# Expert rows selected on TensorE by one-hot products, and gate and up weights read in runs of 2 KB

**Profiler page.** The page is one execution under the profiler, slowest core; times in us unless marked ns, Lnnn a source line. Parts: engine busy times, 40 slices in busy tenths (PEclk is TensorE's granted clock), DMA queues, the critical chain, the costliest instruction groups (busy, mean ns, idle before and its releaser), DMA issues.

```text
span 3760.9 us, 51352 instructions
## 1 busy us (share of the span) xinstructions
PE 3465.7 (92%) x21663; PEld 2351.1 (63%) x21663; DVE 1478.2 (39%) x2488; ACT 571.3 (15%) x1091; POOL 487.8 (13%) x440
## 2 busy tenths in 40 slices
PE   8999999999999877777877759999999999999999
PEld 5887777775545432232322228744588888888888
DVE  4567677786413200000000024472133364554532
ACT  2223222222203000000000013201100010431000
POOL 1410110100000000000000000032000000465511
PEclk9999999999999999999999989999999999999999
DMA  4312111114043899999999986245333322223421
GB/s 120 80 52 60 53 54 51 53 52 149 24 150 156 350 421 422 422 422 421 420 420 420 419 297 155 83 109 118 91 112 112 112 68 90 79 90 122 152 103 73
DMA packets 322844, 672.81 MB, mean 179 GB/s; under 512 B 43276, under 2 KB 228022, under 8 KB 269781
## 3 DMA queue, kind: packets, MB, share of 16 engines
q1 hardware_dynamic: 313301, 635.31, 46.6%
q0 software_dynamic: 8768, 30.42, 2.2%
q10 hardware_dynamic: 576, 4.19, 0.3%
HBM read 639.58 MB, written 47.05 MB: 183 GB/s over the span
## 4 chain that ended last, share of the span: by engine, by line
PE 41%; SPq 23%; issue 1%; DMA 1%; DVE 1%; ACT 0%; POOLq 0%; POOL 0%; DVEq 0%; ACTq 0%
SPq L2211 23%; PE stream_bank L2800 20%; PE stream_bank L2705 7%; PE stream_bank L3466 5%; PE stream_bank L2703 2%; PE experts_run_bank L2257 1%; PE stream_bank L3266 1%; DMA whole_big<-in_expert_w_down 1%; PE stream_bank L3329 1%; PE stream_bank L3353 1%; PE experts_run_bank L2277 0%; PE stream_bank L2589 0%; PE stream_bank L3340 0%; ACT whole_big L2571 0%; PE stream_bank L3318 0%
## 5 line engine op out<-in xcount | busy, mean ns | idle before, releaser
L2800 PE MATMUL stream_bank<-whole_big 128*128 128x256 f32 x3584 | 782.8, 380 | 0.8 <-DVE whole_big L3937 0.6
L2800 PEld LDWEIGHTS stream_bank<-whole_big 128*128 128x128 f32 x3584 | 678.3, 190 | 97.4 <-issue 4.2
L2257 PE MATMUL experts_run_bank<-whole_big 128*64 128x512 f32 x2048 | 489.8, 625 | 170.8 <-DMA whole_big<-in_expert_w_gate 99.3
L332 PE MATMUL first_bank<-whole_big 128*128 128x256 f32 x2240 | 534.8, 388 | 0.0
L2257 PEld LDWEIGHTS experts_run_bank<-whole_big 128*64 128x64 f32 x2048 | 171.7, 143 | 487.4 <-issue 487.1
L332 PEld LDWEIGHTS first_bank<-whole_big 128*128 128x128 f32 x2240 | 412.2, 190 | 89.2 <-issue 30.1
L2851 DVE TENSOR_TENSOR whole_big<-stream_bank,whole_big 128x256 f32<-128x256 f32 x292 | 119.3, 421 | 423.7 <-PE stream_bank L2800 423.5
L2705 PE MATMUL stream_bank<-whole_big 128*128 128x512 f32 x640 | 278.8, 594 | 0.0
L2322 DVE TENSOR_TENSOR whole_big<-whole_big,experts_run_bank 128x512 f32<-128x512 f32 x16 | 11.0, 688 | 643.6 <-PE experts_run_bank L2257 643.6
L2277 PE MATMUL experts_run_bank<-whole_big 128*64 128x512 f32 x1024 | 229.9, 596 | 35.1 <-DMA whole_big<-in_expert_w_down 22.7
L2705 PEld LDWEIGHTS stream_bank<-whole_big 128*128 128x128 f32 x640 | 120.2, 190 | 145.5 <-issue 145.0
(11 more groups left out here) (483 smaller groups left out, 3672.1 us busy)
## 6 DMA issues: line engine op xcount, KB each, us to landing
whole_big<-in_expert_w_gate SPq DMA_DIRECT2D x128, 1024.0 KB, 27.5
whole_big<-in_expert_w_up SPq DMA_DIRECT2D x128, 1024.0 KB, 29.8
whole_big<-in_expert_w_down SPq DMA_DIRECT2D x128, 1024.0 KB, 26.7
whole_big<-in_w_in SPq DMA_DIRECT2D x110, 1024.0 KB, 5.9
whole_big<-in_w_out SPq DMA_DIRECT2D x16, 1024.0 KB, 7.4
whole_big<-in_w_out SPq DMA_DIRECT2D x8, 2048.0 KB, 12.8
gates_two<-whole_big SPq DMA_DIRECT2D x40, 256.0 KB, 8.1
whole_big<-gates_two POOLq DMA_DIRECT2D x40, 256.0 KB, 3.1
```

Source lines behind the costliest of these rows:

```text
L332: mm = pe.matmul(self.place(m), weights[:, k, :], left[:, k, :], start=(k == 0), stop=(k == 7))
L2257: mm = pe.matmul(bank[self.half(h), :], self.x_T[:, PARTS * q + k, self.half(h)], self.ring[slot][:, k, :], start=(q == 0 and k == 0), sto ...
L2800: mm = pe.matmul(self.place[m % 3], weights[:, k, :], left[:, k, :], start=(k == 0), stop=(k == self.k - 1))
```

**Old kernel.**

| | before |
|---|---|
| median of 3 runs | 3763.72 us (3763.69 to 3767.05) |
| the profiled execution's own time | 3762.64 us |
| its span | 3760.9 us |
| PE busy | 3465.7 us (92%) |
| PE weight load busy | 2351.1 us (63%) |
| DVE busy | 1478.2 us (39%) |
| granted TensorE clock, mean | 0.981 |
| DMA | 672.81 MB, mean 179 GB/s |

**Reference program.**

```python
def hierarchical_moe(h, rg_w, rg_b, re_w, re_b, w_gate, w_up, w_down):
    ...
    x_pad = jnp.concatenate([xt, jnp.zeros((1, D), xt.dtype)], axis=0)
    xb = x_pad[slot_tok].reshape(n_blocks, MOE_BLOCK, D)
    def expert_block(args):
        xblk, e = args
        hid = jax.nn.silu(xblk @ w_gate[e]) * (xblk @ w_up[e])
        return hid @ w_down[e]
    ...
def first_block(...):
    ...
    v = rms_norm(h, norm_ffn[l])
    h = h + hierarchical_moe(v, ...)
    return rms_norm(h, norm_final)
```

**Patch.** For all pairs but the first, the gather and the transposes are replaced on PE. VectorE makes a one-hot matrix of four blocks of 128 tokens by 128 slots for the pair, scaled by each token's inverse root (`mark`), and PE multiplies each block of 128 columns of the four row tiles with it (`select`), which gives the rows of the pair transposed in PSUM. The blocks of columns are now contiguous, where the transposes took every fourth column; so the weights of gate and up are laid on the partitions to match, in four runs of 2 KB for each partition instead of one of 8 KB. The down weights are read as before. The gain comes from a tile that is already in SBUF. The first pair and the overflow pass still gather and transpose.

```diff
--- before.py
+++ after.py
@@ -1778,6 +1778,7 @@
 PAIRS = E // 2
 OVER = 15
 SKIP = 1 << 20
+PAIR_STEP = 4096
 PARTS = 4
 RING = 16
 CHUNK = PARTS * T
@@ -1804,7 +1805,7 @@
         self.grp, self.pen, self.open = take(TT), take(NG), take(E)
         self.eid, self.half_i, self.pair, self.odd = take(TT, 2), take(2).bitcast(I32), take(TT, 2), take(TT, 2)
         self.hot, self.both, self.hot_rank = take(TT, 2, E), take(TT, E), take(2, E)
-        self.rank, self.spot = take(TT, 2), take(TT, 2)
+        self.rank, self.spot, self.code = take(TT, 2), take(TT, 2), take(TT, 2)
         self.slots_from = small.at
         self.slot_hot, self.pair_hot = take(2, 2, P), take(2, 2, PAIRS)
         self.stat, self.var, self.inv = take(TT, 4), take(TT), take(TT)
@@ -1832,7 +1833,6 @@
         for first, n, key in ((0, NG, "group"), (EG, E, "expert")):
             sp.dma_start(self.w[:, :, first:first + n], self.a[f"router_{key}_w"][0].rearrange("(k p) g -> p k g", p=P)).then_inc(sem["w_in"], 16)
             sp.dma_start(self.bias[:, first:first + n], self.a[f"router_{key}_b"].broadcast_to([P, n])).then_inc(sem["w_in"], 16)
-        sp.dma_start(self.expert.gain[:, :, :], self.a["norm_ffn"][0].rearrange("(q p k) -> p q k", q=4, k=PARTS)).then_inc(sem["w_in"], 16)
         for c in range(EARLY):
             self.expert.load(sp, c % 2, c, c, None)
 
@@ -2040,6 +2040,8 @@
             do(stt(out=self.spot[:, t, :], in0=self.odd[:, t, :], scalar=1024.0, in1=self.rank[:, t, :], op0=ALU.mult, op1=ALU.add))
             tt(self.slot_hot[:, t % 2, :, :], self.place_no.unsqueeze(1).broadcast_to([P, 2, P]),
                self.spot[:, t, :].unsqueeze(2).broadcast_to([P, 2, P]), ALU.is_equal).then_inc(sem["spread_ready"], 1)
+            do(stt(out=self.code[:, t, :], in0=self.pair[:, t, :], scalar=float(PAIR_STEP), in1=self.spot[:, t, :],
+                   op0=ALU.mult, op1=ALU.add))
 
         def gate():
             gates, wide = self.gates, lambda x, n: x.broadcast_to([P, TT, n])
@@ -2054,7 +2056,7 @@
             do(tt(gates[:, :, 0:1], self.gsum[:, :, :], self.esum[:, :, :], ALU.mult))
             do(tt(gates[:, :, 1:2], gates[:, :, 0:1], self.egap[:, :, :], ALU.mult))
 
-        dve.wait_ge(sem["w_in"], 80)
+        dve.wait_ge(sem["w_in"], 64)
         dve.wait_ge(sem["zeroed"], 2)
         tt(self.w[:, :, :], self.w[:, :, :], self.gain.unsqueeze(2).broadcast_to([P, KD, NL]), ALU.mult).then_inc(sem["weighed"], 1)
         for i in range(16):
@@ -2179,8 +2181,11 @@
                      for i in list(range(RING // 2, RING)) + list(range(RING // 2))]
         region = Region(big[:, MIX_AT:RING_AT])
         self.x_T, self.silu, self.hidden, self.hidden_T = region.take(KD, P), region.take(T), region.take(T), region.take(KF, P)
+        hot_at = region.at
         region.at = KD * T // 2
         self.x, self.y = region.take(D), region.take(D)
+        self.hot = big[:, MIX_AT + hot_at:MIX_AT + hot_at + TT * P].rearrange("p (t s) -> p t s", t=TT)
+        assert hot_at + TT * P <= KD * T // 2
         self.arrived = [s.sem(f"arrived{i}") for i in range(RING)]
         self.used = [s.sem(f"used{i}") for i in range(RING // halves)]
         (self.gathered, self.scattered, self.turned, self.x_ready, self.silu_ready, self.hidden_ready, self.hid_turned,
@@ -2207,7 +2212,7 @@
             view = self.a_in["expert_w_down"][0, e].rearrange("(p k) c -> p k c", k=KF)[:, q, :].rearrange("p (k c) -> p k c", k=PARTS)
         else:
             view = self.a_in["expert_w_gate" if which == 0 else "expert_w_up"][0, e, q * T:(q + 1) * T, :].rearrange(
-                "(p k) c -> p k c", k=PARTS)
+                "(k p) c -> p k c", k=PARTS)
         sp.dma_start(self.ring[slot][:, :, :], view).then_inc(self.arrived[slot], 16)
 
 
@@ -2236,10 +2241,40 @@
         for q in range(4):
             if q >= 2:
                 pe.wait_ge(self.x_ready, 4 * n + q - 1)
-            rows = self.x[:, q * T:(q + 1) * T].rearrange("s (p k) -> s k p", k=PARTS)
+            rows = self.x[:, q * T:(q + 1) * T].rearrange("s (k p) -> s k p", k=PARTS)
             for k in range(PARTS):
                 mm = pe.transpose(self.x_bank[q % 2][:, k * P:(k + 1) * P], rows[:, k, :], self.ident[:, :])
             mm.then_inc(self.turned, 1)
+
+    def select(self, pe, n, rows):
+
+        pe.wait_ge(self.hot_made, n)
+        for q in range(4):
+            if q >= 2:
+                pe.wait_ge(self.x_ready, 4 * n + q - 1)
+            for k in range(PARTS):
+                for t in range(TT):
+                    block = rows[:, t, q * T:(q + 1) * T].rearrange("s (k p) -> s k p", k=PARTS)
+                    mm = pe.matmul(self.x_bank[q % 2][:, k * P:(k + 1) * P], block[:, k, :], self.hot[:, t, :],
+                                   start=(t == 0), stop=(t == TT - 1))
+            mm.then_inc(self.turned, 1)
+
+    def mark(self, dve, n, middle):
+
+        code, place, inv = middle.code, middle.place_no, middle.inv
+        done = 6 * n - 6
+        dve.wait_ge(self.turned, 4 * n)
+        dve.tensor_scalar(code[:, :, :], code[:, :, :], float(PAIR_STEP), None, ALU.subtract).then_inc(self.hot_step, 1)
+        dve.wait_ge(self.hot_step, done + 1)
+        dve.tensor_tensor(self.hot[:, :, :], place.unsqueeze(1).broadcast_to([P, TT, P]),
+                          code[:, :, 0:1].broadcast_to([P, TT, P]), ALU.is_equal).then_inc(self.hot_step, 1)
+        dve.wait_ge(self.hot_step, done + 2)
+        for t in range(TT):
+            dve.scalar_tensor_tensor(out=self.hot[:, t, :], in0=place, scalar=code[:, t, 1:2], in1=self.hot[:, t, :],
+                                     op0=ALU.is_equal, op1=ALU.add).then_inc(self.hot_step, 1)
+        dve.wait_ge(self.hot_step, done + 6)
+        dve.tensor_tensor(self.hot[:, :, :], self.hot[:, :, :], inv.unsqueeze(2).broadcast_to([P, TT, P]),
+                          ALU.mult).then_inc(self.hot_made, 1)
 
     def half(self, h):
         return slice(h * HALF, (h + 1) * HALF)
@@ -2361,6 +2396,7 @@
         o.use_banks(bank)
         free, done = s.sem("free"), s.sem("done")
         run = Overflow(s, bank[3])
+        x.hot_made, x.hot_step = s.sem("hot_made"), s.sem("hot_step")
         turns = PAIRS // 2
 
         def place(i, b):
@@ -2406,9 +2442,6 @@
                 def turn(i, last):
                     for b in range(2):
                         n = 2 * i + b
-                        if not (last and b):
-                            pool.wait_ge(x.turned, 4 * n + 4)
-                            x.gather(pool, bass.ds(n + 1, 1), n + 1)
                         x.scatter(pool, bass.ds(n, 1), n)
 
                 middle.over_gpsimd(pool, run)
@@ -2433,10 +2466,10 @@
                     def turn_next():
                         if last:
                             pe.wait_ge(run.over_done, 1)
-                        x.turn(pe, 2 * i + 1)
+                        x.select(pe, 2 * i + 1, middle.rows)
 
                     x.products(pe, 2 * i, place(i, 0), turn_next)
-                    x.products(pe, 2 * i + 1, place(i, 1), None if last else lambda: x.turn(pe, 2 * i + 2))
+                    x.products(pe, 2 * i + 1, place(i, 1), None if last else lambda: x.select(pe, 2 * i + 2, middle.rows))
 
                 x.turn(pe, 0)
                 with pe.Fori(0, turns - 1) as i:
@@ -2470,6 +2503,7 @@
             @block.vector
             def _(dve):
                 x.take_x(dve, 0)
+                x.mark(dve, 1, middle)
                 do = middle.over_vector(dve, run)
 
                 def turn(i, first=False, last=False):
@@ -2477,6 +2511,8 @@
                         x.hide(dve, 2 * i + b, place(i, b))
                         if not (last and b):
                             x.take_x(dve, 2 * i + b + 1)
+                        if not last:
+                            x.mark(dve, 2 * i + b + 2, middle)
                         x.put_y(dve, 2 * i + b, place(i, b), (2, 3), first=(first and b == 0))
 
                 turn(0, first=True)
@@ -4229,7 +4265,7 @@
         over_table, over_takes = s.sb("over_table", [HALF, OVER], I32), s.sb("over_takes", [HALF, OVER], I32)
         over_expert, over_count = s.sb("over_expert", [1, OVER], I32), s.sb("over_count", [1, 1], I32)
         take, put = s.sb("take", [P, 1], I32), s.sb("put", [P, 1], I32)
-        spread_gain = s.sb("spread_gain", [P, 4, PARTS])
+        spread_gain = more["norm_ffn"].rearrange("p (q k) -> p q k", q=4)
         taps = big[:, TAPS_AT:TAPS_AT + CT * CW].rearrange("p (i w) -> p i w", w=CW)
         first = DenseOne(ahead, a, big)
         opening(nc, a, ident, ones, block_ones, cols, more, taps, big, first)
```

**Predicted.** Expert weights on full DMA engines were taken as the bound: +50 us for smaller packets and -22 us for gathers gave +28 us, near 64.8 us a pair; forecast 3788 us, range 3748 to 3815, chance of slower 0.64.

**Effect.** Change in run time: +0.79%.

| | before | after |
|---|---|---|
| median | 3763.84 us (3763.69 to 3767.05, 4 runs) | 3795.14 us (3792.91 to 3796.8, 4 runs) |
| ratio | | 1.0079 (95% interval 1.0067 to 1.0091) |
| span of the profiled execution | 3760.9 us | 3793.2 us |
| DMA packets | 322844 | 418463 |
| bytes by DMA | 672.81 MB | 664.97 MB |

The account below looks back on a forecast made before the run.

Parts of the forecast that it names:

- the 15 gathers: Expert stage's full DMA queues: 15 gathers leave, saving 25 us by time or 19 us by bytes; taken as 22 us.
- 240 chunks: Gate and up chunks loaded after the ring is first full: 0.21 us more each in 2 KB packets, +50 us.
- The rate of 389 GB/s: Gate and up loads in 2 KB packets: rate taken from w_out panels (392 and 386 GB/s), 2.70 us a chunk.
- the prediction's own doubt: Gate and up loads: contiguous 2 KB rows may flow at 421 GB/s, ending at 3745 us; chance of faster 0.24.
- about 63 us a pair: PE's need in the expert pairs: select 17.7 us, 192 product records 43.8, other transposes, two short waits; just under DMA.
- 0.138 us: PE's select products: time for each 128x128x128 record, from 17.7 us for 128 records, replacing 16 transposes a pair.
- the one-hot work on DVE: DVE in the expert pairs: a few us a pair, fits in its idle time, nothing added.

**Why the prediction was right.**

**Main cause.** The kernel is slower because the gate and up weights come in packets of 2 KB instead of 8 KB, in a stage whose pairs end on full DMA engines. With those packets (and the columns of the transposes to match) put into the kernel before, and none of the one-hot products, it took 3814.69 us, 50.7 us more than before. With them alone put back in the changed kernel (the rows of the weights then unmatched with those of x) it took 3741.97 us, 53.2 us less than the changed kernel's 3795.14. A chunk of 1 MB took 2.71 us instead of 2.486. PE did not pace the pairs: in the changed kernel it waited for each two chunks of up weights, 79 us in a stretch of 800.

**The gathers.** The prediction took 22 us off for the 15 gathers that leave the queues. Two pairs of runs give it: 19.6 us with the weights in runs of 2 KB (3814.69 against 3795.14 us) and 21.9 us in runs of 8 KB (3763.84 against 3741.97 us). Their 7.8 MB at 421 GB/s are 18.6 us, an estimate. The gain was real and of the forecast size; it was given back more than twice over on the same queue.

**The sum.** The prediction put +50 us for 240 chunks at 0.21 us each and -22 us for the gathers, +28 us in all, or 3791.7 us; the 3788 that it gave in the end lie 4 us under its own sum, with no reason said. Measured were 53.2 and 21.9 us, +31.3. The rate of 389 GB/s was read from the panels of another weight (the output projection), where 6 KB lie between the runs; the contiguous runs here gave 388. That the one stood for the other was assumed, not known: the prediction's own doubt was that contiguous runs might flow at 421 GB/s, with 3745 us. That condition did not hold; its time was near that of another kernel, runs of 8 KB with the select products, 3742 us.

The profiled executions show the two terms apart from the rest. From the start of the first gate product to the start of the last down group the kernel before took 972.7 us, with runs of 2 KB alone 1022.8, the changed kernel 1002.8, and with its packets put back 950.6. The first gate group of the changed kernel ran at a granted clock of 0.92 and took 29.91 us, where it took 27.69 us at 1.00 in the other three (below, the changed kernel and the one with its packets put back):

```profile
1239.21 29.91 PE L2292 MATMUL experts_run_bank<-whole_big 128*64 128x512 f32 x128 [0.99 <-DVE whole_big L2350]
```

```profile
1237.70 27.69 PE L2292 MATMUL experts_run_bank<-whole_big 128*64 128x512 f32 x128 [0.99 <-DVE whole_big L2350]
```

Without those 2.2 us the packets cost 50 us and the gathers' leaving gave 22 us, whichever pair of runs is taken: both terms as forecast. The ring was full then, and the queue moved nothing in the changed kernel from 1239.2 to 1245 us, until PE had freed a buffer; so a loss there is taken to last. That is a reading of the traces, and no run tested it.

**PE.** The prediction had PE need about 63 us a pair, just under DMA's 64.8. DMA's was right (64.75 measured), PE's too large: while the changed kernel worked off its full ring, its select groups were 57.3 us apart. The record of a 128x128x128 product was taken at 0.138 us, 17.7 us for 128 records of another stage; in the select group it took 14.56/128 = 0.114 us. Those 128 records are four groups in the kernel before:

```profile
2237.97 6.14 PE L2589 MATMUL stream_bank<-whole_big 128*128 128x128 f32 x32 [25.01 <-DVE whole_big L2554]
2254.07 3.84 PE L2589 MATMUL stream_bank<-whole_big 128*128 128x128 f32 x32 [1.40 <-DVE whole_big L2554]
2272.29 3.84 PE L2589 MATMUL stream_bank<-whole_big 128*128 128x128 f32 x32 [0.56 <-DVE whole_big L2554]
2290.21 3.84 PE L2589 MATMUL stream_bank<-whole_big 128*128 128x128 f32 x32 [0.27 <-DVE whole_big L2554]
```

The first came after 25 us of idle time and ran at a granted clock of 0.60, the others at 1.00: 2.3 of the 3.1 us too much are the lower clock. The rest, and the 0.228 us taken for a wide record (3.65/16) where a long run gives 27.67/128 = 0.216, is the end of a group, which counts once and not for each record: 64 wide records took 13.95 us and 128 took 27.67, so 0.214 us each and 0.2 us for the end. Nothing hung on it, as DMA paced the pairs. Had PE truly needed 63 us, though, runs of 8 KB could not have brought a pair to 61.2 us. For the one-hot work on DVE the prediction added nothing: DVE's busy time rose by 29.9 us in 600, some 3 us a pair, and no wait of PE for it shows in the changed kernel from 1400 to 2200 us.

**What the prediction did not see** is what the two halves of the change have to do with one another. It costed the select products without asking what step their columns have. With the runs of 8 KB kept and the columns therefore at a step of four, the select group took 30.1 us instead of 14.6, a pair 72.7 us at PE's pace, and the kernel 3925 us. So shorter runs were the price of fast weight loads, not an addition beside them. The middle way costs little of either: in two runs of 4 KB, with columns at a step of two, a chunk took 2.555 us and the select group 15.3 us, and the kernel took 3758.8 us, 0.9987 of the kernel before (0.9977 to 0.9996).

**Smaller terms.** The changed kernel's first gate product starts 2.6 us later (1239.21 against 1236.61 us), and from there to the start of the last down group it takes 30.1 us more (1002.8 against 972.7), 2.2 of them the first gate group's at the lower clock; together that is the span's growth of 32.3 us but for 0.4. The later start does not come with the runs of 2 KB, which alone in the kernel before left it at 1236.32 us; the four kernels with select products start at 1237.65 to 1239.21. What in them makes it was not tried. PE's granted clock in the stretch from 1450 to 2050 us rose from 0.95 to 1.00, the upper level of 2.4 GHz; its longest idle time there fell from 5.9 to 1.8 us, and with the gather kept and runs of 2 KB, where it was 6.5 us, the clock stayed at 0.95. As PE waits for DMA either way, that gained nothing.

**What to carry to other kernels.**

Where a stage ends on full DMA engines, count packets as well as bytes: work moved off the queues is worth about its bytes over the rate (18.6 us by that estimate, 20 to 22 measured), and a layout that cuts the runs costs a fixed time for every packet more. Before a layout is changed to suit one engine, measure the steps between: here half the run length cost a third of what a quarter did (17 us against 53), and a step of two columns cost PE nearly nothing where a step of four doubled the time. When a row of a profile is taken as a price, look at the granted clock and the waits of its groups first: here they made 0.138 us out of 0.114. And a smaller wait on the bound is no gain if the engine that waited was only given more to do.

**What the runs showed of the hardware.**

- A fixed time for each DMA packet. A chunk is 65,536 B to each of 16 engines: 8 packets of 8 KB took 2.486 us (311 ns each), 16 of 4 KB 2.555 us (160 ns), 32 of 2 KB 2.705 us (84.5 ns). From the first and the last, a packet costs 9.1 ns and 75.4 ns for each 2 KB; that gives 159.9 ns for 4 KB, where 159.7 was measured. At 75.4 ns for 2 KB, 16 engines would move 435 GB/s, an estimate; by this fit the fixed part keeps runs of 8 KB at 422. The fit does not tell where the fixed time arises. The Trainium skill, "DMA: Bandwidth & Descriptors", section "Why small descriptors are slow (HBM only)", has a fixed 3 cycles or so for a packet on the engine's inner bus, and besides 32 bytes of descriptor data to fetch for each operation; if the bus has the 850 MHz that the same page gives for the fabric, the 3 cycles are 3.5 ns, an estimate from the page, and under half of the 9.1 ns of these runs. What the descriptor data adds is in their figure and not in that one. Its section "Specifications" puts line rate at 512 B and up; here 2 KB gave 388 GB/s and 8 KB 422, so the trace differs.
- Weight loads of float32 columns depend on the step between them: 128 select records took 14.56 us at a step of one, 15.34 us at two and 30.13 us at four, with mean PEld times of 192, 196 and 329 ns. In the transposes the loads took 209 ns in the mean at a step of four and 140 at a step of one. Which part of the load is slow at a step of four, and what a step of three or eight does, was not tried.
